# The x projection and the gates as plain float32 products instead of three float32r products of high and low halves

### What is the reference?

```python
h = layer_norm(concat([meta, x]), ln_in_g, ln_in_b)
proj = h @ w_in                       # x part, gate part, pool part, merge logits
xc = causal_conv4(proj[..., :1024]) + conv_b
r = sigmoid(xc_blocks @ w_rg + b_rg)  # 4 blocks of 256 channels
i = sigmoid(xc_blocks @ w_ig + b_ig)
log_a = 8 * r * log_sigmoid(lru_L)
a, mult = exp(log_a), sqrt(-expm1(2 * log_a))
_, hs = associative_scan(a1 * a2, a2 * b1 + b2, (a, mult * i * xc))
y_a = (hs * gelu(gate)) @ w_proj_a
```

### What does the change do?

The three float32r products become one plain float32 product, read straight from the weight tile in `ring`, from `ht` (all rows, transposed, float32) and from `X` (the convolved channels). All splits are gone: `rows_high`, `rows_low`, `xc_high`, `xc_low`, GpSimd's 24 instructions on the weight tiles, and their buffers. In the room of these buffers the ring gets 18 tiles in place of 16, and `wo`, `lnh` and `keys` have room of their own: `wo` is issued once 12 of the 16 x units are done, `lnh` and `keys` right behind it. `X` is now 4 channels deep in place of 8, so `conv(c)` for c of 4 and more waits for the gates that read the old content (`ri_done`, `gi_done`), the gated input goes to `IT` in place of `X`, and `gates_out` waits for `ya_ready` in place of `gi_done`. A slot of an `rnn` tile is free when it has been multiplied, no longer when it has been split. The products of channels 6 and 7 (L386) move from GpSimd to VectorE.

```diff
-RING = 16
+RING = 18
...
-POOL_PRODUCTS = (6, 7)
+WO_AFTER = 12
...
-    ht_hi = place("ht_hi", [P, C, SEQ], F32R, r)
-    ht_lo = place("ht_lo", [P, C, SEQ], F32R, r)
-    whi = place("whi", [P, 2, D], F32R, r)
-    wlo = place("wlo", [P, 2, D], F32R, r)
+    ht = place("ht", [P, C, SEQ], F32, r)
+    ht32 = ht[:, :, SEQ - PW:SEQ]
...
-    xc_hi = place("xc_hi", [P, 4, SEQ], F32R, r)
-    xc_lo = place("xc_lo", [P, 4, SEQ], F32R, r)
     at_x = [r[0]]
-    X = place("X", [P, C, SEQ], F32, r)
-    at_a = r[0]
+    X = place("X", [P, 4, SEQ], F32, r)
     A = place("A", [P, 4, SEQ], F32, r)
-    at_m = [r[0]]
+    at_m = r[0]
     M = place("M", [P, 4, SEQ], F32, r)
     at_late = [r[0] + 2 * SEQ * 4]
     RT = place("RT", [P, 4, SEQ], F32, r)
     at_later = [r[0] + 2 * SEQ * 4]
     IT = place("IT", [P, 4, SEQ], F32, r)
+    wo = place("wo", [P, C, D], F32, r)
+    at_end = r[0]
+    lnh = place("lnh", [P, 2, 2, HD], F32, r)
+    keys = place("keys", [P, 2, D], F32, r)
...
-                        sp.wait_ge(rnn_split if last[0] == "rnn" else used, CONSUMED[last])
+                        if last[0] == "rnn":
+                            sp.wait_ge(*rnn_multiplied(last[1]))
+                        else:
+                            sp.wait_ge(used, CONSUMED[last])
...
-            for m in range(len(RNN)):
-                raw = ring[:, ring_slot(("rnn", m)), :]
-                pool.wait_ge(*ring_full(("rnn", m)))
-                if m >= 2:
-                    pool.wait_ge(*rnn_multiplied(m - 2))
-                G.tensor_scalar(whi[:, m % 2, :], raw, 1.0, 0.0, ALU.mult, ALU.add).then_inc(rnn_hi, 1)
-                pool.wait_ge(rnn_hi, m + 1)
-                G.tensor_tensor(wlo[:, m % 2, :], raw, whi[:, m % 2, :].bitcast(F32), ALU.subtract)\
-                    .then_inc(rnn_split, 1)
-
-            pool.wait_ge(x_done, len(X_UNITS))
+            pool.wait_ge(x_done, WO_AFTER)
             for k in range(C):
                 G.dma_start(wo[:, k, :], wo_d[k * P:(k + 1) * P, :]).then_inc(wo_in, 16)
 
-            pool.wait_ge(*rnn_multiplied(len(RNN) - 1))
             for half in range(2):
                 G.dma_start(lnh[half * OWN:(half + 1) * OWN, :, :, :].rearrange("p n k d -> p (n k d)"),
                             ln_d[half:half + 1, :].partition_broadcast(OWN)).then_inc(lnh_in, 16)
...
-            for c in POOL_PRODUCTS:
-                pool.wait_ge(mult_done, c + 1)
-                pool.wait_ge(gi_done, c + 1)
-                G.tensor_tensor(X[:, c, :], X[:, c, :], M[:, c % 4, :], ALU.mult).then_inc(b_ready, 1)
...
-                pe.wait_ge(rnn_split, m + 1)
+                pe.wait_ge(*ring_full(("rnn", m)))
                 if u >= 2:
                     pe.wait_ge(x_evac, u - 1)
                 cols = SPAN[half]
                 out = ps[:, X_BANK[u % 2], 0:cols.stop - cols.start]
+                tile = ring[:, ring_slot(("rnn", m)), :]
                 for k in range(C):
-                    if u == 0 and k == C // 2:
-
-                        pe.wait_ge(ht_split, 4)
-                    w = slice(k * P, (k + 1) * P)
-                    last = three(out, whi[:, m % 2, w], wlo[:, m % 2, w], ht_hi[:, k, cols], ht_lo[:, k, cols],
-                                 k == 0, k == C - 1)
+                    last = mm(out, tile[:, k * P:(k + 1) * P], ht[:, k, cols], start=k == 0, stop=k == C - 1)
...
                 m = RNN_AT[("g", n)]
-                pe.wait_ge(rnn_split, m + 1)
-                pe.wait_ge(xc_split, 2 * n + 2)
+                pe.wait_ge(*ring_full(("rnn", m)))
+                pe.wait_ge(conv_done, 2 * n + 2)
+                tile = ring[:, ring_slot(("rnn", m)), :]
                 for o in range(4):
                     for half in range(2):
                         u = 8 * n + 2 * o + half
@@ -508,10 +471,8 @@
                         cols = SPAN[half]
                         for kc in range(2):
                             at = (o // 2) * 512 + kc * 256 + (o % 2) * P
-                            x = (2 * n + kc) % 4
-                            last = three(ps[:, RI_BANK[u % len(RI_BANK)], 0:cols.stop - cols.start],
-                                         whi[:, m % 2, at:at + P], wlo[:, m % 2, at:at + P],
-                                         xc_hi[:, x, cols], xc_lo[:, x, cols], kc == 0, kc == 1)
+                            last = mm(ps[:, RI_BANK[u % len(RI_BANK)], 0:cols.stop - cols.start],
+                                      tile[:, at:at + P], X[:, (2 * n + kc) % 4, cols], start=kc == 0, stop=kc == 1)
...
-            pe.wait_ge(ht_split, 3)
+            pe.wait_ge(rows_act, 3)
+            pe.wait_ge(rows_dve, 3)
...
-            def rows_high(t):
-                row, rows = TILES[t]
-                for b in range(2):
-                    act.wait_ge((rows_act, rows_dve)[b], t + 1)
-                    chunks = slice(b * C // 2, (b + 1) * C // 2)
-                    S_.activation(ht_hi[:, chunks, row:row + rows], transposed_rows(t)[:, chunks, :], ACT.Copy)\
-                        .then_inc(ht_hi_done, 1)
...
-            def xc_high(c):
-                act.wait_ge(conv_done, c + 1)
-                if c >= 4:
-
-                    act.wait_ge(ri_done, 8 * ((c - 4) // 2) + 8)
-                S_.activation(xc_hi[:, c % 4, :], X[:, c, :], ACT.Copy).then_inc(xc_hi_done, 1)
...
-                    act.wait_ge(gi_done, 2 * n - 2)
+                    act.wait_ge(ya_ready, 2 * n - 2)
...
-            def rows_low(t):
-                row, rows = TILES[t]
-                for b in range(2):
-                    dve.wait_ge(ht_hi_done, 2 * SPLIT_ORDER.index(t) + b + 1)
-                    chunks = slice(b * C // 2, (b + 1) * C // 2)
-                    V.tensor_tensor(ht_lo[:, chunks, row:row + rows], transposed_rows(t)[:, chunks, :],
-                                    ht_hi[:, chunks, row:row + rows].bitcast(F32), ALU.subtract).then_inc(ht_split, 1)
...
+                if c >= 4:
+                    dve.wait_ge(ri_done, 8 * ((c - 4) // 2) + 8)
+                    dve.wait_ge(gi_done, c - 3)
+                x, y = xrp[:, c % 2, :], X[:, c % 4, :]
...
-            def xc_low(c):
-                dve.wait_ge(xc_hi_done, c + 1)
-                V.tensor_tensor(xc_lo[:, c % 4, :], X[:, c, :], xc_hi[:, c % 4, :].bitcast(F32), ALU.subtract)\
-                    .then_inc(xc_split, 1)
...
-                dve.wait_ge(xc_split, c + 1)
-                V.scalar_tensor_tensor(X[:, c, :], IT[:, c % 4, :], 1.0, X[:, c, :], ALU.add, ALU.mult)\
+                V.scalar_tensor_tensor(IT[:, c % 4, :], IT[:, c % 4, :], 1.0, X[:, c % 4, :], ALU.add, ALU.mult)\
...
-                if c in POOL_PRODUCTS:
-                    dve.wait_ge(b_ready, POOL_PRODUCTS.index(c) + 1)
-                else:
-                    ch.done(V.tensor_tensor(X[:, c, :], X[:, c, :], M[:, c % 4, :], ALU.mult))
-                    ch.wait()
-                ch.done(V.tensor_tensor_scan(M[:, c % 4, :], A[:, c % 4, :], X[:, c, :], 0.0, ALU.mult, ALU.add))
+                ch.done(V.tensor_tensor(IT[:, c % 4, :], IT[:, c % 4, :], M[:, c % 4, :], ALU.mult))
+                ch.wait()
+                ch.done(V.tensor_tensor_scan(M[:, c % 4, :], A[:, c % 4, :], IT[:, c % 4, :], 0.0, ALU.mult, ALU.add))
...
```

More of the change, by code:

```diff
@@ L21 @@
 F32 = mybir.dt.float32
-F32R = mybir.dt.float32r
 U32 = mybir.dt.uint32
@@ L55 @@
 OWN_TILE = 0
-SPLIT_ORDER = (1, 2, 0, 3, 4)
 SPAN = (slice(0, 2 * P), slice(2 * P, SEQ))
@@ L102 @@
 for _name in STREAM:
-    CONSUMED[_name] = 1 + sum((other[0] == "rnn") == (_name[0] == "rnn") for other in STREAM[:POS[_name]])
+    CONSUMED[_name] = 1 + sum(other[0] != "rnn" for other in STREAM[:POS[_name]])
 RNN = [("x", 0), ("x", 1), ("x", 2), ("x", 3), ("g", 0), ("x", 4), ("x", 5), ("g", 1), ("x", 6), ("x", 7),
@@ L158, in layer @@
     htown = place("htown", [P, D], F32)
-    ht32 = place("ht32", [P, C, PW], F32)
     gr = place("gr", [P, HD], F32)
@@ L191, in layer @@
     IT = place("IT", [P, 4, SEQ], F32, r)
+    wo = place("wo", [P, C, D], F32, r)
+    at_end = r[0]
+    lnh = place("lnh", [P, 2, 2, HD], F32, r)
+    keys = place("keys", [P, 2, D], F32, r)
     pooled = [place(f"pooled{g}", [P, C, OWN], F32, (at_late, at_later)[g // 2]) for g in range(POOL_GROUPS)]
-    sums = place("sums", [P, 2, C, PW], F32, [at_a])
+    sums = place("sums", [P, 2, C, PW], F32, [at_m])
     assert 2 * C * PW <= 4 * SEQ and 2 * C * OWN <= 2 * SEQ
     htok = place("htok", [P, NT - 1, D], F32, at_x)
+    assert at_x[0] <= at_m
     def tile_rows(t):
@@ L201, in tile_rows @@
         return htown[0:rows, :] if t == OWN_TILE else htok[0:rows, t - 1, :]
-    h32 = place("h32", [P, 2, C, P], F32, at_m)
-    assert at_x[0] <= at_a and at_m[0] <= at_a + 8 * SEQ * 4
     def transposed_rows(t):
-        rows = TILES[t][1]
-        return ht32[:, :, PW - OWN:PW] if t == OWN_TILE else h32[:, (t - 1) % 2, :, 0:rows]
-    r = [region]
-    wo = place("wo", [P, C, D], F32, r)
```

(36 more changed lines are left out.)

19 lines of the change are left out of this document (removed).

### What does the profiler show before the change?

How to read it: one execution, slowest core, us unless ns; L and a number is a source line. 1 busy time by engine, 2 the same in 40 slices (tenths; PEclk the granted TensorE clock), 3 DMA queues, 4 the chain that set the end, 5 groups by cost and what they waited for, 6 DMA issues and landing times.

```text
span 393.3 us, 4057 instructions; the slowest of 8 cores (386.8 to 393.3 us)
## 1 busy us (share of the span) xinstructions
PE 270.2 (69%) x1387; PEld 141.9 (36%) x1387; DVE 259.4 (66%) x588; ACT 104.4 (27%) x234; POOL 132.6 (34%) x110
## 2 busy tenths in 40 slices
PE   3779969799998878988624566435665265666860
PEld 3456869598795633553101100001100010110420
DVE  3987999859899383344689544796447974444461
ACT  1527223527755861011312000121001200000020
POOL 0520743336174130126131733316443063444000
PEclk9969998999999898999875855558555585555895
DMA  7999994671876999949999999999999999999930
GB/s 202 314 332 317 332 316 170 177 257 47 254 282 214 301 287 323 358 127 285 312 342 341 342 338 337 337 344 339 329 346 332 332 350 324 348 337 342 342 131 27
DMA packets 22423, 112.75 MB, mean 287 GB/s; under 512 B 2930, under 2 KB 3186, under 8 KB 14082
## 3 DMA queue, kind: packets, MB, share of 16 engines
q0 software_dynamic: 11008, 73.93, 56.0%
q1 hardware_dynamic: 11106, 38.45, 30.1%
q10 hardware_dynamic: 288, 0.11, 0.2%
HBM read 111.70 MB, written 0.26 MB: 285 GB/s over the span
## 4 chain that ended last, share of the span: by engine, by line
DMA 33%; DVE 28%; PE 24%; issue 7%; ACT 4%; POOL 1%; SPq 0%; DVEq 0%; POOLq 0%
DMA uv<-uv_d,idx 32%; PE ps L426 11%; DVE X L996 6%; PE ps L419 3%; PE ps L421 3%; PE ps L420 3%; DVE M L1029 2%; DMA htok<-xs_d 2%; DVE X L992 2%; DVE ht_lo L905 1%; DVE X L1027 1%; POOL uv L403 1%; DVE xrp L989 1%; PE ps L628 1%; DVE diag L1222 1%
## 5 line engine op out<-in xcount | busy, mean ns | idle before, releaser
L426 PE MATMUL ps<-uv,diag 128*64 128x512 f32 x256 | 102.9, 920 | 83.6 <-DVE diag L1222 83.3
L1215 DVE CUSTOM_DVE_ANT_0 junk<-h1dup,uv 128x1024 f32<-128x1024 f32 x64 | 78.4, 1226 | 67.9 <-DMA uv<-uv_d,idx 67.6
L403 POOL DMA_INDIRECT uv<-uv_d,idx x63 | 72.7, 1155 | 119.1 <-PE ps L426 106.3
L426 PEld LDWEIGHTS ps<-uv,diag 128*64 128x64 f32 x256 | 18.5, 182 | 164.0 <-DVE diag L1222 159.6
L871 ACT ACTIVATE gz<-z 128x1 f32<-128x1 f32 x64 | 13.0, 203 | 150.5 <-DVE z L1215 150.5
L419 PE MATMUL ps<-ht_hi,whi 128*128 128x256 f32 (+1 forms) x128 | 39.0, 305 | 6.0 <-ACT xrp L694 3.4
L369 POOL TENSOR_SCALAR whi<-ring 128x1024 fp32r<-128x1024 f32 x12 | 14.8, 1236 | 70.8 <-PE ps L421 56.9
L421 PE MATMUL ps<-ht_hi,wlo 128*128 128x256 f32 (+1 forms) x128 | 38.1, 298 | 0.0
L420 PE MATMUL ps<-ht_lo,whi 128*128 128x256 f32 (+1 forms) x128 | 38.0, 297 | 0.0
L371 POOL TENSOR_TENSOR wlo<-ring,whi 128x1024 fp32r<-128x1024 f32 x12 | 31.3, 2605 | 1.0
L419 PEld LDWEIGHTS ps<-ht_hi,whi 128*128 128x128 f32 x128 | 25.9, 203 | 9.8 <-issue 5.4
(11 more groups left out here) (178 smaller groups left out, 380.2 us busy)
## 6 DMA issues: line engine op xcount, KB each, us to landing
ring<-wgl_d SPq DMA_DIRECT2D x16, 512.0 KB, 15.0
ring<-wq_d SPq DMA_DIRECT2D x16, 512.0 KB, 20.5
ring<-wrnn_d SPq DMA_DIRECT2D x12, 512.0 KB, 14.0
ring<-wgr_d SPq DMA_DIRECT2D x8, 512.0 KB, 14.5
ring<-wpa_d SPq DMA_DIRECT2D x8, 512.0 KB, 11.2
wo<-wo_d POOLq DMA_DIRECT2D x8, 512.0 KB, 14.2
ring<-wxp_d SPq DMA_DIRECT2D x4, 512.0 KB, 13.5
ring<-wpb_d SPq DMA_DIRECT2D x4, 512.0 KB, 6.2
```

The source lines that it names most:

```text
L403: G.indirect_dma_start(uv[:, j % BUFS, :], None, uv_d, bass.IndirectOffsetOnAxis(ap=idx[:, j:j + 1], axis=0))\
L426: last = mm(ps[half * OWN:(half + 1) * OWN, bank, :], stationary, tile[:, half * HD:(half + 1) * HD], start=start, stop=stop)
L1215: V.tensor_tensor_reduce(junk[:, :], h1dup[:, :], uv[:, j % BUFS, 0:D], 1.0, 0.0, ALU.mult, ALU.add, z[:, j:j + 1]).then_inc(z_ready, 1)
```

### How fast was the old version?

| | us |
|---|---|
| three runs | 396.91, 396.26, 396.59 (median 396.59) |
| span of the profiled execution, slowest core (core 6) | 393.3 |
| spans of the eight cores | 386.8 to 393.3 |
| busy in the span: TensorE / VectorE / ScalarE / GpSimd | 270.2 / 259.4 / 104.4 / 132.6 |
| DMA | 112.75 MB, mean 287 GB/s |

### What did the forecast say?

TensorE, nearly full, was taken to bound the front part. Gains of 1.9 to 2.0 us at the last gate and 0.5 behind it gave -2.4 us, -1.5 with a short clock drop: 396.6 becomes 395.1 us, range 392.8 to 399.0.

### What happened to the run time?

Change in run time: -0.47%.

The changed kernel takes 394.37 us (median of 20 runs), the one before 396.39 us (20 runs). The ratio is 0.9953, with a 95% interval of 0.9938 to 0.9968: 1.3 to 2.5 us faster, where 1.5 was forecast.

The account below looks back on a forecast made before the run.

Parts of the forecast that it names:

- TensorE's cost: Plain float32 records take 216 or 229 ns, a chunk or gate block 7.12 us, 1.26 more; 15 us over 12.
- rival of 12 ns more a record: Gap between full-width TensorE records makes the stretch 3.3 us longer; 397.5 to 400 us, chance 0.20.
- two cycles a column for the product: Full-width products at half the assumed cycles: TensorE needs 44 us less, total 367 us; chance 0.02.
- GpSimd holds VectorE: A convolution's first VectorE instruction takes 0.56 us alone, 2.71 beside GpSimd's subtraction; these waits go with the splits.
- +5 us if VectorE stays slow: Rival: GpSimd is not what slows VectorE, so TensorE's 14 us add to some 5 of waits; 401 us, chance 0.03.
- The stretch: From x(0, second half) to the last gate product: 97.2 us forecast, against 96.4 before.
- The start: Before x(0, second half): the wait for `ht_lo` goes, so the stretch starts at 35.5 us in place of 38.1.
- The tail: Behind the last gate: ScalarE's part the same, four recurrences 8.8 us in place of 9.3, so 0.5 us gained.
- The gather rounds: Rival: the rounds take the gain back, or the start doesn't hold its clock; 396.3 us, chance 0.24.
- The total: Whole kernel: -1.5 us, median 396.6 to 395.1 us; the band of -0.8 to -3.5 us has chance 0.48.

Follow-up runs that it names:

- experiment 5: Kernel before the change, with GpSimd's two instructions on each weight tile cut to 128 of 1024 columns from the third tile on; ratio 0.9639 to the kernel before.
- experiment 2: Kernel of experiment 1 with GpSimd's 24 split instructions on the weight tiles back, into buffers nobody reads; ratio 0.9998 to the kernel before.
- experiment 7: Changed kernel with six small TensorE products added behind each of the ya products of channels 3 to 6; 392.81 us, ratio 0.9919 to the kernel before.
- experiment 1: Changed kernel with the transfers put back: ring of 16 tiles, `wo` after 16 x units, `lnh` behind the last gate; ratio 0.9949 to the kernel before.

### Why was the prediction right?

- **TensorE's cost**: 14.0 us measured in the stretch (experiment 5), where 14 was forecast (15 with the units ahead of it). Records of 256 and 272 columns were forecast at a mean of 222.5 ns; 64 of them took 14.34 us, 224 each. The rival of 12 ns more a record is out, and two cycles a column for the product with it. The Trainium skill (FP8 and Floating Point Precision, TensorE Precision Notes) speaks of 4 passes for true FP32. This trace agrees: two records of 224 ns for 264 columns are 1.70 ns a column, and 4 cycles at 2.4 GHz are 1.67.
- **GpSimd holds VectorE**: 2.53 to 2.67 us beside its subtraction, 0.56 without (experiment 2). The Trainium skill (SBUF — State Buffer, SBUF: two separate sides) has one port pair that GpSimd shares with VectorE's instructions in a 2-port mode or with two SBUF inputs, and that the first to start locks for its whole instruction. The rows agree with a lock: VectorE's instruction at 80.27 ends at 82.94, 0.3 us behind the subtraction that started with it. But the step from there to the rival "+5 us if VectorE stays slow" was wrong: with VectorE's convolutions as slow as before (38.7 us in sum for 40.1), the stretch stayed 96.8. In the kernel before, TensorE's wait for `wlo` itself was 0.09 us on core 6; its waits of 3.23, 2.56 and 2.49 us were for ScalarE, the longest of them for ScalarE behind a slowed convolution. How the 12.2 us divide among these was not tried.
- **The stretch**: 96.8 us on all eight cores for 97.2, granted 1.00, no wait over 0.5 us. It was 93.3 to 96.3 before, though, and the sum took the longest, core 6's, at 96.4. Over the cores it became 1.8 us longer, where the forecast had 0.8.
- **The start**: 34.5 to 36.4 us for 35.5, at 2.4 us gained in the mean. One core of eight had the low clock there.
- **The tail** is the step that missed. The recurrences took 8.7 us (forecast 8.8), and cores 3, 6 and 7 went from 39.5 or more to 38.9. But "the same" did not hold on cores 0 to 2: 41.5 us. The forecast left the clock out of this part. Before, every core had 0.50 for 3.4 us there, behind a wait of 2.2 us between ya products, and a tail of 39.5 to 40.2. In the change VectorE makes all four last recurrences whole, the ya products come every 2.17 us and take 1.08, and behind these waits the clock was granted 0.50 for 6.8 us on cores 0 to 2, for 3.4 us on 4 and 5 (tail 39.5) and not at all on the other three. The long drop is 2.6 us on the slowest core, and experiment 7 gave 2.4 back. So the first gather was at 173.5 us on it and at 170.6 on core 6, where 171 to 173 was forecast for all.
- **The gather rounds** took nothing visible back: 217.7 to 219.5 us from first gather to end, before 217.0 to 219.8. The transfers were worth nothing that experiment 1 could show.
- **The total**: in the two profiles the first gather came 0.3 us earlier in the mean and 0.9 us at the latest, while the median time fell by 2.0 (interval 1.3 to 2.5). One profile of each kernel doesn't settle the difference; the three ratios (0.9953, 0.9959, and 0.9949 for experiment 1) agree on 1.6 to 2.0 us. That the total lies within 0.5 us of the forecast is in part luck: the stretch grew by 1 us more than forecast over the cores, and the slowest core's tail got longer where 0.5 us less was forecast, so the stages as profiled add up to less than the gain that was measured.

### What carries over to other kernels?

When an edit trades one engine's work for another's, price each side alone: here +14.0 and -12.2 us, with 2.4 us won at the start, hid behind a change of -1.9, and taking only the second (another engine for the same work) was worth 9 us. GpSimd's long elementwise instructions also cost VectorE time beside them; where VectorE is what others wait for, ask whether ScalarE has the time. Where TensorE waits in short regular gaps, look at the granted clock behind them, and fill the gaps only if they are really there.
